# Hybrid decoder layer on 8 cores: memory attention moved to the first two attention phases, conv to the last two

### Which function is being tuned?

```python
h = rmsnorm(x, g_mix)
u, c_gate, b_gate, q, k, v, q_m = split(h @ w_in)        # widths 3 x 512, 3 x 1024, 512
y_conv = rmsnorm(b_gate * causal_conv3(c_gate * u), g_conv_out)
q, k   = rope(rmsnorm(q, g_q)), rope(rmsnorm(k, g_k))    # 8 heads, each of two 64-wide maps
a      = softmax(q1 k1) - lam * softmax(q2 k2)           # causal
y_diff = rmsnorm(a @ v, g_sub) * (1 - lam_init)
kv_m   = rmsnorm(mem, g_mem) @ w_mem_kv                  # 256 memory rows
y_mem  = rmsnorm(cross_attention(q_m, kv_m), g_mem_out)  # 4 heads of 128
x = x + concat(y_conv, y_diff, y_mem) @ w_o
x = x + (silu(rmsnorm(x) @ w_gate) * (rmsnorm(x) @ w_up)) @ w_down   # hidden 5632
```

### Which lines change?

The fills of the four phases are dealt out anew. The memory keys, values and queries and the memory attention go to the first two phases; the four conv chunks go to the third and fourth. The memory attention of a group of four tiles is woven between matmul pieces of the projection of pair 2, where it stood by itself before. The mixed memory outputs go to `mix_d` and come back. Conv chunks 0 to 2 are scaled where they have come back over `hT`; chunk 3 is copied there directly. The output weights have other slots and load times, and the first two tiles of the output projection do column group 3 last.

```diff
-RATE = (2.45, 2.45, 1.7, 1.6)
+RATE = (1.75, 2.3, 1.87, 1.8)
...
+        def mix_load(tg):
+            P.settle("sp", bhT[4 * tg:4 * tg + 4])
+            ...  # three DMAs: raw_d[0:3], mix_d[4:10], mix_d[12:16] of this group into mixT
+        def conv_scale(tg):
+            tsl = slice(tg * 512, (tg + 1) * 512)
+            for j in range(4):
+                b = bMT[tg][j // 3]
+                dve(lambda e, j=j: e.scalar_tensor_tensor(out=mixT[:, j, tsl], in0=mixT[:, j, tsl], scalar=c_gconv[:, j:j + 1], in1=ssq[:, tg, :], op0=ALU.mult, op1=ALU.mult),
+                    [b, bcst, bssq[tg]], [b])
...
         def conv_sq():
...
+                if j == 3:
+                    after(2, lambda: rsqrt_act(ssq[:, tg, :], ssq[:, tg, :], 512.0, [bssq[tg]], [bssq[tg]]))
+                    if tg < 3:
+                        after(8, lambda: conv_scale(tg))
...
                 def c1(i=i, tsl=tsl, tg=tg):
...
+                    else:
+                        P.settle("pool", bhT[4 * tg:4 * tg + 4])
+                        pool(lambda e: e.tensor_copy(mixT[:, 3, tsl], y1), [by1], [bMT[tg][1]])
+                        mix_load(tg)
...
-        phase(attn(0), chain_(conv(0, 3, 4), lambda: wl(1, 3), proj(1, 0, 2), lambda: [wl(12 + i, i) for i in range(3)],
-                              conv(1, 3, 4), lambda: (wl(2, 3), wl(5, 4))), RATE[0])
-        phase(attn(1), chain_(proj(2, 0, 2), lambda: (wl(3, 0), wl(15, 1), wl(16, 2)), conv(2, 3, 4), lambda: wl(17, 3),
-                              conv(3, 0, 4), lambda: (wl(20, 0), wl(21, 4)), conv_flush()), RATE[1])
-        phase(attn(2), chain_(weave(proj(3, 1, 3), conv_fin(), 4), lambda: (wl(22, 1), wl(23, 2), wl(18, 3)), mem_kv(), mem_k(), lambda: wl(19, 4), mem_v()), RATE[2])
-        phase(attn(3), chain_(wo_early(), qm_all()), RATE[3])
-        wlo(31, pju, bpju, "pju")
+        phase(attn(0), chain_(mem_kv(), mem_k(), lambda: (wl(22, 3), wl(23, 4)), proj(1, 0, 2), lambda: [wl(12 + i, i) for i in range(3)],
+                              mem_v(), lambda: (wl(18, 3), wl(19, 4))), RATE[0])
...
+        def phase1():
...
+            for t in range(2):
+                yield from proj_tile(2, t, 0, 2)
+            p = 2
+            for tg in range(4):
+                for n in range(4):
+                    yield from qm_tile(4 * tg + n)
...
+                k = 4 if tg < 2 else 3
+                yield from weave(chain_(*[proj_tile(2, t, 0, 2) for t in range(p, p + k)]), mem_side(tg), 4)
+                p += k
...
+        phase(attn(1), chain_(phase1(), lambda: [wl(15 + i, i) for i in range(3)]), RATE[1])
+        phase(attn(2), chain_(proj(3, 0, 2), lambda: (to_conv(), wl(2, 0), wl(5, 1), wl(3, 2)), conv(0, 3, 4), lambda: wl(1, 3)), RATE[2])
+        wo_early()
+        phase(attn(3), chain_(conv(1, 3, 4), lambda: (wl(29, 3, 8), wl(26, 4, 8)), conv(2, 0, 1), lambda: wl(30, 0, 8),
+                              conv(3, 2, 1), lambda: (wl(27, 1, 8), wl(31, 2, 8)), conv_flush()), RATE[3])
...
+        for t in range(2):
+            for cg in range(3):
+                wo_mm(t, cg)
+        for t in range(2):
+            wo_mm(t, 3)
+            wo_end(t)
```

More of the change, by code:

```diff
@@ L240, in build @@
     run_d = dt("run", [S, D], F32, kind="Internal").ap()
-    mix_d = dt("mix", [10, 128, S], BF16, kind="Internal").ap()
-    raw_d = dt("raw", [4, 128, S], BF16, kind="Internal").ap()
+    mix_d = dt("mix", [16, 128, S], BF16, kind="Internal").ap()
+    raw_d = dt("raw", [3, 128, S], BF16, kind="Internal").ap()
     with contextlib.ExitStack() as es:
@@ L612, in build @@
         braw = [[Buf("raw%d_%d" % (j, g)) for g in range(4)] for j in range(4)]
-        bmixd = [[Buf("mixd%d_%d" % (c, g)) for g in range(4)] for c in range(10)]
+        bmixd = [[Buf("mixd%d_%d" % (c, g)) for g in range(4)] for c in range(16)]
+        mixT = hT
+        bMT = [[Buf("mixT%d_%d" % (g, c)) for c in range(4)] for g in range(4)]
         pend_sq = [None]
+        cdone = []
+        def mix_load(tg):
+            P.settle("sp", bhT[4 * tg:4 * tg + 4])
+            tsl = slice(tg * 512, (tg + 1) * 512)
+            P.op("sp", lambda e: e.dma_start(out=mixT[:, 0:3, tsl], in_=raw_d[0:3, :, tsl].rearrange("c p t -> p c t")),
+                 reads=[braw[k][tg] for k in range(3)], writes=[bMT[tg][0]], dma_key="mx0_%d" % tg)
+            P.op("sp", lambda e: e.dma_start(out=mixT[:, 4:10, tsl], in_=mix_d[4:10, :, tsl].rearrange("c p t -> p c t")),
+                 reads=[bmixd[k][tg] for k in range(4, 10)], writes=[bMT[tg][2]], dma_key="mx1_%d" % tg)
+            P.op("sp", lambda e: e.dma_start(out=mixT[:, 12:16, tsl], in_=mix_d[12:16, :, tsl].rearrange("c p t -> p c t")),
+                 reads=[bmixd[k][tg] for k in range(12, 16)], writes=[bMT[tg][3]], dma_key="mx2_%d" % tg)
+        def conv_scale(tg):
+            tsl = slice(tg * 512, (tg + 1) * 512)
+            for j in range(4):
+                b = bMT[tg][j // 3]
+                dve(lambda e, j=j: e.scalar_tensor_tensor(out=mixT[:, j, tsl], in0=mixT[:, j, tsl], scalar=c_gconv[:, j:j + 1], in1=ssq[:, tg, :], op0=ALU.mult, op1=ALU.mult),
+                    [b, bcst, bssq[tg]], [b])
         def conv_sq():
@@ L621, in conv_sq @@
                 pe(lambda e: e.matmul(bank(bk), lhsT=onesb, rhs=sqc[i], start=True, stop=True), [bsqc[i], bones], [PB[bk]])
-                if j == 0:
+                if j == sq0:
                     dve(lambda e: e.tensor_copy(ssq[:, tg, :], bank(bk)), [PB[bk]], [bssq[tg]])
@@ L627, in conv_sq @@
                 yield T512
+                if j == 3:
+                    after(2, lambda: rsqrt_act(ssq[:, tg, :], ssq[:, tg, :], 512.0, [bssq[tg]], [bssq[tg]]))
+                    if tg < 3:
+                        after(8, lambda: conv_scale(tg))
+        sq0 = 0
         def conv(j, ua, ub):
@@ L662, in c1 @@
                 def c1(i=i, tsl=tsl, tg=tg):
-                    pool(lambda e: e.tensor_copy(cstg[i], y1), [by1], [bcstg[i]])
                     act(lambda e: e.activation(out=sqc[i], in_=y1, func=AF.Square), [by1], [bsqc[i]])
-                    P.op("sp", lambda e: e.dma_start(out=raw_d[j][:, tsl], in_=cstg[i]), reads=[bcstg[i]], writes=[braw[j][tg]], dma_key="raw%d" % i)
+                    if j < 3:
+                        pool(lambda e: e.tensor_copy(cstg[i], y1), [by1], [bcstg[i]])
+                        P.op("sp", lambda e: e.dma_start(out=raw_d[j][:, tsl], in_=cstg[i]), reads=[bcstg[i]], writes=[braw[j][tg]], dma_key="raw%d" % i)
+                    else:
+                        P.settle("pool", bhT[4 * tg:4 * tg + 4])
+                        pool(lambda e: e.tensor_copy(mixT[:, 3, tsl], y1), [by1], [bMT[tg][1]])
+                        mix_load(tg)
                     pend_sq[0] = (j, tg, i)
+                    if j == 3:
+                        cdone.append(tg)
                 after(2, c1)
@@ L672, in conv_flush @@
             yield from conv_sq()
[L674 to L709, removed]
         conv_bufs = bz2 + [buS, by1] + bsqc + bcstg + bssq
         SC = 0.125
-        mix3 = U[2].rearrange("p (c t) -> p c t", c=2)
+        mix3 = arena_t[:, proj_base:proj_base + 4096].rearrange("p (c t) -> p c t", c=2)
         bmix3 = [[Buf("mix3_%d_%d" % (c, g)) for g in range(4)] for c in range(2)]
@@ L875, in build @@
             if t == 8:
-                wl(0, 3)
+                wl(20, 3)
             if t == 10:
-                wl(4, 4)
+                wl(21, 4)
             if t > 0:
@@ L919, in mem_k @@
             for hm in range(4):
-                ui = (0, 4)[hm // 2]
+                ui = 3 + hm // 2
                 w = w16(ui)
@@ L935, in mem_v @@
                 for half in range(2):
-                    w = w16(1 + half)
+                    w = w16(3 + half)
                     bk = take()
-                    yield from mm_group(bank(bk, 256), lambda kc: memT[:, kc, mt * 128:(mt + 1) * 128], lambda kc: w[:, kc, :], 16, [bU[1 + half], bmemT], bk, T256, 8)
+                    yield from mm_group(bank(bk, 256), lambda kc: memT[:, kc, mt * 128:(mt + 1) * 128], lambda kc: w[:, kc, :], 16, [bU[3 + half], bmemT], bk, T256, 8)
                     act(lambda e, bk=bk, mt=mt, half=half: e.activation(out=Vm4[:, mt, 2 * half:2 * half + 2, 0:128], in_=bank(bk, 256).rearrange("p (h d) -> p h d", h=2), func=AF.Copy), [PB[bk]], [bVm])
                     give(bk)
-        phase(attn(2), chain_(weave(proj(3, 1, 3), conv_fin(), 4), lambda: (wl(22, 1), wl(23, 2), wl(18, 3)), mem_kv(), mem_k(), lambda: wl(19, 4), mem_v()), RATE[2])
+        phase(attn(0), chain_(mem_kv(), mem_k(), lambda: (wl(22, 3), wl(23, 4)), proj(1, 0, 2), lambda: [wl(12 + i, i) for i in range(3)],
+                              mem_v(), lambda: (wl(18, 3), wl(19, 4))), RATE[0])
         AR.off = cb_
@@ L950, in build @@
         st5 = AR.alloc(16, F32)
+        mcp = [AR.alloc(512) for _ in range(2)]
+        bmcp = [Buf("mcp0"), Buf("mcp1")]
         assert AR.off <= conv_end
@@ L956, in build @@
```

(117 more changed lines are left out.)

### What does the profiler show before the change?

The page is one execution under the profiler, slowest core; times in us unless marked ns, Lnnn a source line. Parts: engine busy times, 40 slices in busy tenths (PEclk is TensorE's granted clock), DMA queues, the critical chain, the costliest instruction groups (busy, mean ns, idle before and its releaser), DMA issues.

```text
span 3262.7 us, 45379 instructions; the slowest of 8 cores (3240.5 to 3262.7 us)
## 1 busy us (share of the span) xinstructions
PE 3019.3 (93%) x17268; PEld 1489.8 (46%) x17268; DVE 915.8 (28%) x1737; ACT 631.3 (19%) x1031; POOL 290.9 (9%) x482
## 2 busy tenths in 40 slices
PE   4999988999777699999999999999999999999997
PEld 3545555445544344444444444444444444444443
DVE  4644454446355333300012100022100022100122
ACT  3434434344555411100000000000000000000000
POOL 3411122012100011100000000000000000000000
PEclk9999999999898799999999999999999999999999
DMA  7420210321441364331238822258622279422088
GB/s 193 107 51 5 48 33 13 56 49 46 83 82 33 79 184 149 122 67 35 36 93 226 199 39 39 39 130 226 167 39 39 39 193 227 102 39 39 12 205 213
DMA packets 116773, 308.26 MB, mean 94 GB/s; under 512 B 12624, under 2 KB 26960, under 8 KB 104016
## 3 DMA queue, kind: packets, MB, share of 16 engines
q1 hardware_dynamic: 96976, 202.59, 21.1%
q0 software_dynamic: 19584, 102.77, 18.6%
HBM read 316.84 MB, written 91.23 MB: 125 GB/s over the span
## 4 chain that ended last, share of the span: by engine, by line
PE 69%; DMA 16%; DVE 7%; issue 4%; ACT 2%; POOL 1%; SPq 1%; DVEq 0%; ACTq 0%; POOLq 0%
PE ps L1194 36%; PE ps L511 20%; DMA run<-arena 10%; PE ps L1227 5%; DMA out<-arena 3%; PE ps L752 3%; PE ps L734 2%; DMA arena<-run 1%; DVE arena L791 1%; DVE arena L793 1%; DMA arena<-x 1%; PE ps L489 1%; ACT arena L814 1%; POOL arena L803 1%; PE ps L526 1%
## 5 line engine op out<-in xcount | busy, mean ns | idle before, releaser
L1194 PE MATMUL ps<-arena 128*128 128x512 bf16 x5632 | 1223.7, 380 | 15.7 <-DVE arena L1230 15.7
L511 PE MATMUL ps<-arena 128*128 128x512 bf16 (+1 forms) x4224 | 863.7, 355 | 16.6 <-DVE arena L536 6.5
L1194 PEld LDWEIGHTS ps<-arena 128*128 128x128 bf16 x5632 | 552.5, 98 | 686.3 <-issue 27.3
L1227 PE MATMUL ps<-arena 128*128 128x512 bf16 x2816 | 615.4, 382 | 12.9 <-DVE arena L1199 11.5
L511 PEld LDWEIGHTS ps<-arena 128*128 128x128 bf16 x4224 | 396.4, 99 | 383.0 <-issue 75.2
L1227 PEld LDWEIGHTS ps<-arena 128*128 128x128 bf16 x2816 | 276.4, 98 | 351.9 <-issue 25.3
L1199 DVE TENSOR_TENSOR arena<-ps,arena 128x1024 bf16<-128x1024 f32 x88 | 107.7, 1224 | 1083.2 <-ACT arena L1198 1083.2
L1198 ACT ACTIVATE arena<-ps 128x1024 bf16<-128x1024 f32 x88 | 90.1, 1024 | 1603.8 <-PE ps L1194 1603.8
L1230 DVE TENSOR_TENSOR arena<-ps,arena 128x512 f32<-128x512 f32 x256 | 177.0, 691 | 511.3 <-DMA arena<-run 290.8
L814 ACT ACTIVATE arena<-ps 128x1024 bf16<-128x1024 f32 (+1 forms) x288 | 276.7, 971 | 102.4 <-PE ps L734 101.2
L752 PE MATMUL ps<-arena 128*128 128x129 bf16 x2176 | 181.5, 228 | 49.7 <-DVE arena L793 23.8
(11 more groups left out here) (101 smaller groups left out, 1020.9 us busy)
## 6 DMA issues: line engine op xcount, KB each, us to landing
arena<-run SPq DMA_DIRECT2D x256, 256.0 KB, 5.5
run<-arena SPq DMA_DIRECT2D x192, 256.0 KB, 5.7
arena<-wgu POOLq DMA_DIRECT2D x88, 512.0 KB, 7.1
arena<-x SPq DMA_DIRECT2D x32, 1024.0 KB, 4.9
arena<-wmix POOLq DMA_DIRECT2D x32, 1024.0 KB, 13.7
arena<-wd POOLq DMA_DIRECT2D x16, 1408.0 KB, 15.6
run<-arena SPq DMA_DIRECT2D x16, 1024.0 KB, 4.0
out<-arena SPq DMA_DIRECT2D x64, 256.0 KB, 6.2
```

The costliest lines, as they stand in the source:

```text
L511: ins = e.matmul(out, lhsT=l_, rhs=r_, start=(kc == 0), stop=(kc == nk - 1))
L1194: ins = e.matmul(bank(bo_ + hf), lhsT=w[:, kc, :], rhs=hT[:, kc, tsl], start=(kc == 0), stop=(kc == KC - 1))
L1227: ins = e.matmul(bank(bk), lhsT=actT[:, ci, rsl], rhs=wdv[:, ci, :], start=(ci == 0), stop=(ci == UC - 1))
```

### How long did it take before?

| what | value |
|---|---|
| median of 3 runs | 3293.36 us (3255.5 to 3312.19) |
| profiled execution, its own time | 3264.59 us |
| span of its slowest core | 3262.7 us (all cores 3240.5 to 3262.7) |
| TensorE busy | 3019.3 us, 93% of the span |
| VectorE, ScalarE, GpSimd busy | 915.8, 631.3, 290.9 us |
| mean granted TensorE clock, slowest core | 0.973 |
| output projection and first stages, line 511 matmuls | 863.7 us, 4224 of them |
| feed-forward matmuls, lines 1194 and 1227 | 1223.7 and 615.4 us |

### What was expected?

TensorE was taken to bound the four phases: 107 us idle in place of 139, and 12 us in place of 38 for the clock, make 58 us less, all on the path: 3215 us, range 3175 to 3265 us.

### What happened to the run time?

The edit cost 2.0% of the run time.

The changed kernel is slower: 3343.2 us (3334.72 to 3347.54, 4 runs), against 3275.78 us (3255.5 to 3312.19, now 4 runs) for the kernel before. The ratio is 1.020, with a 95% interval of 1.0136 to 1.0263. In some executions of every kernel here the cores of one die show a lower granted clock and take longer; the ratios leave out those in which one die is over 1% longer than the other or the time over 1.5% above the fastest, and a kernel with only one other execution has no ratio. The profiled execution took 3334.72 us, with a span of 3333.1 us on its slowest core.

What follows compares the result with a forecast made beforehand.

Steps and rivals of the forecast that it cites:

- Weaving gives the short steps cover: Second phase: memory attention woven between projection matmuls, so its short steps no longer stand alone; 30 us of TensorE idle time.
- The 56 us of idle time in the fourth phase are those of the short steps: Fourth phase before the change: TensorE idle 56 us at clock 0.90, where the fill is short, dependent memory-attention steps.
- What is added is small: Added loads: 13 chunks come back over the normed x instead of 10, and a 640 KB load lands in 6.0 us.
- The first phase costs what the third did, 25 us: First phase: it gets the fill the third phase had before, so TensorE is idle for 25 us.
- The conv phases are idle for 22 us each, the end for 8: Third and fourth phases resemble the old first two, 22 us idle each; the end loses a 9.1 us wait, keeps 8.
- The clock gives back 26 us, 12 us in place of 38: Four phases and their end: busy time lost to a clock below 0.99 falls from about 38 us to 12 us.
- The strongest way to the other side: Late loads hold VectorE's conv scaling and attention epilogues, memory steps share two banks with projection; 15 to 20 us per phase, about 3270 us.

### Why was the prediction wrong?

The prediction was 58 us less, 3215 us, and the kernel took 3343.2 us, 2.0% more than before. (3215 us is 58 us below 3273 us, which is none of the times before: from the profiled execution it would be 3207 us, from the median of the three first executions 3235 us. This changes nothing below.)

**Main cause.** The memory attention took its idle time along to its new place and got more of it there. In the fourth phase and behind it, it had come with 68.7 us of idle TensorE; in the second phase, together with the projection of pair 2, it comes with 107.1 us. The prediction had put 30 us there, on the step "so the short steps no longer stand alone". That step failed. The traces place the 38 us that were added: 21 us in the woven stretches (39.9 against 19.0 us), 13 us at the end of the phase (22.9 against 9.6 us), 4 us in the tiles. They are the largest part of the 59 us of idle time that the phases gained; 11 us more are in the first phase against the old third, and 10 us in the conv phases with the new end against the old first two. With the memory steps taken out of the weave (a turn of the attention after each, and the phase's rate raised to match) and the weights and staging tiles ready a stage ahead, the rest of the change kept, the second phase became 45 us shorter, and the ratio to the kernel before fell from 1.020 to 1.0011, with an interval of 0.9982 to 1.0041. That last ratio is too kind: the traces still have the four phases and their end 19 us and the output projection 11 us longer than before. By the median core, where the kernel before and the one with both edits are compared at a granted clock of at least 0.970, the change cost 79 us (3325 against 3246 us), and the two edits gave 53 us of it back (3272 us). So these two causes are about two thirds of the loss. The rest is those 19 and 11 us, less what the feed-forward part varies by, and no edit here took it away.

- *Weaving gives the short steps cover.* It did the opposite. The attention leaves two PSUM banks for everything else. An open projection tile keeps one of them until its norm has read it, and its transposes, its value matmul, the transposes of the attention's output and all the memory steps pass through the other. TensorE takes its list in order, so a projection matmul waits until the memory exponential has read out a bank: such waits of other work behind the memory steps' banks are 26.4 us in the second phase, and with the memory steps by themselves none is left. Unweaving alone gave a ratio of 1.0108 and 32 us less idle time, some 20 us of it ahead of the end of the phase. With no memory step passing through a bank at all the idle time apart from the phase's end fell by 28 us. So this is worth 20 to 28 us. Whether a weave with a turn of the attention after each memory step would have done as well was not tried.
- *The 56 us of idle time in the fourth phase are those of the short steps.* About 56 us stayed in the second phase even with no memory step passing through a bank, and 40 us of the old 68.7 us lay in the stretches of query tiles, not in the memory steps. The prediction read the whole 56 us of its fourth window as the cost of a short fill of dependent memory steps; the trace, cut at the first and last memory matmul of each group, says 19 us. What part of the tiles' waiting is the norm chain and what the attention's own was not tested.
- *What is added is small.* That counted loads, and not what a stage had covered. The old order had a conv chunk between every two projections, and under it the next projection's weights came in. The new order has projection of pair 2 straight before that of pair 3, and the second phase ended in 22.9 us of idle time at a clock of 0.50, with a 128 KB store landing after 13.0 us beside three weight loads. Loading ahead and two more staging tiles, with nothing else changed, took 12.5 us of idle time from that end and gave a ratio of 1.0135. The output projection, put at nothing, became 14.7 us longer: the x rows at its start land after 34.8 us beside the mix and the weights, 12.4 us before.
- *The first phase costs what the third did, 25 us.* It costs 39.5 us. ScalarE waits 12.7 us for the memory rows, 3.0 us in the kernel before, and TensorE 12.9 us behind it. Nothing was ready to cover this: projection tiles put in front waited 18.8 us for their own weights and made the phase 14 us longer, and turns of the attention put in front left the 39 us of idle time as they were.
- *The conv phases are idle for 22 us each, the end for 8.* Near: 22.1, 25.5 and 6.9 us. But that is no gain over what conv had cost where it was, 17.7 and 27.1 us.
- *The clock gives back 26 us, 12 us in place of 38.* It took 15 us more, 54 us in place of 39. The low clock lay where the idle time lay: the first two phases, 594 us, ran at 0.90 and 0.89. This term hung on the idle time and fell with it.

The strongest way to the other side that was named had the two banks in it, with 3270 us; the size was too small, and its other part, late landings holding VectorE through the conv scaling, does not show: on the core of these figures VectorE waited for no DMA in the third and fourth phase.

The Trainium skill, in "DMA: Bandwidth & Descriptors", section "Issuing engines are not separate DMA queues", says that DMAs of all issuing engines run on the same 16 DMA engines and interleave. The trace agrees: the small stores, from another queue than the weights, land after 1.8 us in the median of the phases and after 13.0 us beside the three weight loads.

### What carries over to other kernels?

When work is re-dealt between phases, its idle time moves with it unless the change removes what it waits for: cut the old phase at that work's first and last instruction and count its waits there before booking them as gain. Before weaving two kinds of work, count who holds the free PSUM banks: here two kinds shared two banks, and this cost 20 to 28 us. Check what each stage had been covering, above all the weight loads and small stores between two stages that use the same slots.

### What did the runs show of the hardware?

- The same four 512-column matmuls took 1.86 us in the stretch with a granted clock of 0.50 (the level of 1.2 GHz) and 1.02 to 1.04 us at full clock. Eight took 3.58 us at 0.52, and twelve 2.76 us at full clock, so each one more took 0.43 and 0.215 us. The clock stood at 0.50 from 723 to 752 us, while TensorE was busy for only 6.13 of 29 us. The Trainium skill, in "TensorE: Matmul & The Clock Gate", section "Wait — 56ns, not 53.3ns?", gives 426.7 and 215.7 ns from start to start of such matmuls at the two levels; the trace agrees.
- A store of 128 KB landed after 1.8 us in the median of the phases, and after 13.0 us beside three weight loads of 1024 KB.
- Filling a wait with attention alone, at a rate raised from 1.75 to 2.35, did not pay: with the single wait gone, the first phase was 8 us longer and its clock 0.88 in place of 0.91 on the same core, with 39 us idle in both.
